# Projections spread over head 0, a rebuilt router chain, and ten number stores placed behind the leading pair's later round

### What does this kernel compute?

```python
k_nope, v = _mla_decompress(ckv_keys, w_ukv)          # ckv @ w_ukv, 4 heads
att = _mla_attend(q_nope, q_rope, k_nope, kr_keys, v)  # softmax per head
out = jnp.concatenate([conv_out, att], axis=-1) @ w_out
...
x = x + gt1 * _rmsnorm(out, g_post1)
h = _rmsnorm(x, g_pre2) * (1.0 + sc2) + sh2
# router: best of 4 groups, then the best 2 of its 8 experts
g_top, g_idx = lax.top_k(softmax(h @ w_rg + b_rg), 1)
e_top, e_idx = lax.top_k(softmax(e_sel), 2)
e_w = e_top / sum(e_top) * g_top
for e in range(32):
    out = out + gates[:, e:e+1] * ((silu(h @ w_gate[e]) * (h @ w_up[e])) @ w_down[e])
x = x + gt2 * _rmsnorm(out, g_post2)
```

### What was edited?

The key and value projections are spread between the score and turning steps of head 0, and the wait for the copies to end and for the state's store to land is gone. The convolution half of P0 stands ahead of O3. The blocks' order behind the output projection is another; the last block's norm works in halves on ACT and DVE; the additions of GpSimd go into a fused DVE instruction. The router product sums two halves in two column groups of PE. The number products move from DVE to ACT, and some copies and steps of the places are gone or stand later. The first gathered rows are turned and copied in halves. On GpSimd, `first_rounds` waits for the leading pair's later round and scatters its result, then stores the ten numbers and reads the lists back; before, the numbers came first.

```diff
+POST = ["P0", "P1", "ht0", "P2", "rt0", "ht1", "P3", "rl0", "rt1", "ht2", "P4", "rl1", "rt2", "rl2", "ht3", "rt3", "rl3",
+        "ht4", "rt4", "rl4"]
+BETWEEN = (("rl1", "rt2"), ("rl2", "ht3", "rt3", "rl3"))
...
 def head_groups(h):
     names = []
+    if h == 0:
+        names += ["k0", "k1"]
     if h < H:
         names += [f"S{h * NT}", f"S{h * NT + 1}"]
     if h:
         names += [f"T{(h - 1) * NT + 2}", f"T{(h - 1) * NT + 3}"]
+    else:
+        names += ["v0", "v1"]
     if h < H:
         names += [f"S{h * NT + 2}", f"S{h * NT + 3}"]
+    if h == 0:
+        names += ["v2", "v3"]
+    if h < H:
+        names.append(f"S{h * NT + 4}")
     if h:
+        names += ["P0"] if h == H else []
         names.append(f"O{h - 1}")
+    else:
+        names += ["v4", "v5", "k2", "k3"]
     if h < H:
-        names += [f"S{h * NT + 4}", f"T{h * NT}", f"T{h * NT + 1}", f"T{h * NT + 4}"]
+        names += [f"T{h * NT}", f"T{h * NT + 1}", f"T{h * NT + 4}"]
     return names
...
-    names += ["state"] + [f"k{h}" for h in range(H)] + [f"v{t}" for t in range(KT)]
+    names.append("state")
     for h in range(H + 1):
         names += head_groups(h)
-    return names + POST + ["pos", "table0", "table1"]
+    return names + POST[1:] + ["pos", "table0", "table1"]
...
-            landed(sp, "v5")
+            landed(sp, "k3")
...
-            gp.wait_ge(b2_in, 32)
-            for b in range(NT - 1):
-                gp.wait_ge(h2m_ready, b + 1)
-                gp.tensor_tensor(h2[:, b % 2, :], h2[:, b % 2, :], b2[:, min(b, 1), :], ALU.add).then_inc(h2_ready, 1)
...
-                    scatter_ids()
-                    later_ids()
-                elif 1 < pair < PAIRS - 2:
-                    gp.wait_ge(e_tr, pair + 1)
-                    gather(xg[:, s, :], idg[:, 0, pair + 2:pair + 3], xg_in[s])
-                more_rounds(pair, n)
+                    first_rounds(n)
+                else:
+                    if 1 < pair < PAIRS - 2:
+                        gp.wait_ge(e_tr, pair + 1)
+                        gather(xg[:, s, :], idg[:, 0, pair + 2:pair + 3], xg_in[s])
+                    more_rounds(pair, n)
...
+            def rows_of_round(r, pair, at):
+                gp.wait_ge(r_tr, at - 1)
+                gp.tensor_copy(idx[:, 0:1], flat_idg[:, bass.ds(r * PAIRS + pair, 1)])
+                gp.drain()
+                gather(xg_more, idx[:, 0:1], r_xg)
+            def round_out(r, pair, at):
+                gp.wait_ge(r_ys, at + 1)
+                gp.tensor_copy(idx[:, 1:2], flat_ids[:, bass.ds(r * PAIRS + pair, 1)])
+                gp.drain()
+                scatter(ys_more, idx[:, 1:2], r_st)
+                gp.wait_ge(r_st, 16 * at)
+                gp.sem_inc(r_free, 1)
+            def first_rounds(n):
+                with gp.If(n > 0):
+                    gp.wait_ge(r_ys, 2)
+                    scatter(ys_more, ids[:, 1, 0:1], r_st)
+                scatter_ids()
+                later_ids()
+                with gp.If(n > 0):
+                    gp.wait_ge(r_st, 16)
+                    gp.sem_inc(r_free, 1)
+                    with gp.Fori(1, n + 1) as r:
+                        at = gp.snap(r + 0)
+                        with gp.If(r > 1):
+                            rows_of_round(r, 0, at)
+                            round_out(r, 0, at)
+                gp.sem_inc(r_pair, 1)
...
-                            gp.wait_ge(r_tr, at - 1)
-                            gp.tensor_copy(idx[:, 0:1], flat_idg[:, bass.ds(r * PAIRS + pair, 1)])
-                            gp.drain()
-                            gather(xg_more, idx[:, 0:1], r_xg)
-                        gp.wait_ge(r_ys, at + 1)
-                        gp.tensor_copy(idx[:, 1:2], flat_ids[:, bass.ds(r * PAIRS + pair, 1)])
-                        gp.drain()
-                        scatter(ys_more, idx[:, 1:2], r_st)
-                        gp.wait_ge(r_st, 16 * at)
-                        gp.sem_inc(r_free, 1)
+                            rows_of_round(r, pair, at)
+                        round_out(r, pair, at)
...
-            for h in range(H):
-                name = f"k{h}"
-                landed(act, name)
-                act.activation(kn[:, h, TP + PAST:], pp(name)[:, 0:TS], ACT.Copy)
-                free(act.activation(kn[:, h, 0:TP + PAST], pp(name)[:, 512:512 + TP + PAST], ACT.Copy), name)
-            for t in range(KT):
-                name = f"v{t}"
-                landed(act, name)
-                free(act.activation(vv[:, t, :], pp(name)[:, 0:512], ACT.Copy), name)
-            act.drain().then_inc(proj_act, 1)
-            act.wait_ge(state_out, 32)
...
+                    if kind == "P":
+                        continue
+                    if kind == "k":
+                        landed(act, name)
+                        act.activation(kn[:, n, TP + PAST:], g[:, 0:TS], ACT.Copy)
+                        free(act.activation(kn[:, n, 0:TP + PAST], g[:, 512:512 + TP + PAST], ACT.Copy), name)
+                    elif kind == "v":
+                        landed(act, name)
+                        free(act.activation(vv[:, n, :], g[:, 0:512], ACT.Copy), name)
...
+                    act.activation(lg[0:G + E], pp(name)[0:G + E, 0:P], ACT.Identity, bias=rbias[:])
+                    free(act.activation(lg[DR:], pp(name)[DR:DR + G + E, 0:P], ACT.Copy), name)
...
+                if name == f"P{NT - 1}":
+                    half = h2T[1].rearrange("p k t -> p (k t)")[:, 0:512]
+                    landed(act, "rt1")
+                    act.wait_ge(p_half, 1)
+                    act.activation(half, pp(name)[:, 0:512], ACT.Square, accum_out=stat[:, 0, b:b + 1]).then_inc(pss, 1)
                     landed(act, name)
-                    if b:
-                        act.wait_ge(x1_ready, b)
+                    act.wait_ge(pss, NT)
+                    act.activation(half, pp(name)[:, 512:], ACT.Square, accum_out=stat[:, 3, b:b + 1]).then_inc(pss, 1)
+                    act.wait_ge(rest_ready, 1)
+                    act.wait_ge(pss, NT + 1)
+                    act.activation(stat[:, 5, b:b + 1], stat[:, 3, b:b + 1], ACT.Sqrt, bias=stat[:, 1, b:b + 1], scale=1.0 / D).then_inc(psd, 1)
+                    for other in BETWEEN[0]:
+                        read_out(other)
+                    act.wait_ge(x1_ready, NT)
+                    act.activation(po[:, 0:512], x[:, b, 0:512], ACT.Square, accum_out=stat[:, 0, b:b + 1]).then_inc(xss, 1)
+                    act.wait_ge(x1_ready, NT + 1)
+                    act.activation(po[:, 512:], x[:, b, 512:], ACT.Square, accum_out=stat[:, 6, b:b + 1]).then_inc(xss, 1)
+                    act.wait_ge(x_rest, 1)
+                    act.wait_ge(xss, NT + 1)
+                    act.activation(stat[:, 7, b:b + 1], stat[:, 6, b:b + 1], ACT.Sqrt, bias=stat[:, 1, b:b + 1], scale=1.0 / D).then_inc(xsd, 1)
+                    for other in BETWEEN[1]:
+                        read_out(other)
+                    act.wait_ge(h2_ready, NT)
...
+            for c, hit in enumerate(chosen):
+                act.wait_ge(oh_ready, c + 1)
+                for b in range(NT):
+                    act.activation(number[:, c, b, 0, :], hit[:, b, :], ACT.Copy, scale=cst[:, C_HI + c * NT + b:C_HI + c * NT + b + 1])
+                act.activation(number[:, c, :, 1, :], hit, ACT.Copy, scale=cst[:, C_LO:C_LO + 1]).then_inc(number_ready, 1)
...
+            act.wait_ge(t_half, 1)
+            columns_out(xT[:, 0, 0:KD // 2], ps[:, 6:7, :], D // 2).then_inc(xT_half, 1)
             act.wait_ge(e_tr, 1)
-            columns_out(xT[:, 0], ps[:, 6:8, :], D).then_inc(e_xT, 1)
+            columns_out(xT[:, 0, KD // 2:], ps[:, 7:8, :], D // 2).then_inc(e_xT, 1)
...
+            def second_norm(b):
+                v = min(b, 1)
+                if b >= 2:
+                    dve.wait_ge(h2_st[b % 2], 16 * (b // 2))
+                    landed(dve, f"ht{b - 2}")
+                dve.tensor_tensor(h2[:, b % 2, :], x[:, b, :], a2[:, v, :], ALU.mult)
+                if b < NT - 1:
                     dve.wait_ge(xss, b + 1)
                     dve.tensor_scalar(stat[:, 4, b:b + 1], stat[:, 6, b:b + 1], 1.0 / D, EPS, ALU.mult, ALU.add).then_inc(xvar, 1)
+                dve.wait_ge(xsd, b + 1)
+                dve.reciprocal(stat[:, 7, b:b + 1], stat[:, 7, b:b + 1])
+                dve.drain()
+                dve.scalar_tensor_tensor(h2[:, b % 2, :], h2[:, b % 2, :], stat[:, 7, b:b + 1], b2[:, v, :], ALU.mult, ALU.add).then_inc(h2_ready, 1)
+            for b in range(NT - 1):
+                name = f"P{b}"
+                dve.wait_ge(pss, b + 1)
+                dve.tensor_scalar(stat[:, 4, b:b + 1], stat[:, 3, b:b + 1], 1.0 / D, EPS, ALU.mult, ALU.add).then_inc(pvar, 1)
+                dve.wait_ge(psd, b + 1)
+                dve.reciprocal(stat[:, 5, b:b + 1], stat[:, 5, b:b + 1])
+                dve.drain()
```

(177 more changed lines are left out.)

36 lines of the change are left out of this document (10 added, 26 removed).

### What did one profiled run look like?

The page is one execution under the profiler, slowest core; times in us unless marked ns, Lnnn a source line. Parts: engine busy times, 40 slices in busy tenths (PEclk is TensorE's granted clock), DMA queues, the critical chain, the costliest instruction groups (busy, mean ns, idle before and its releaser), DMA issues.

```text
span 692.6 us, 9338 instructions
## 1 busy us (share of the span) xinstructions
PE 581.2 (84%) x3734; PEld 338.6 (49%) x3734; DVE 264.4 (38%) x455; ACT 150.9 (22%) x301; POOL 81.0 (12%) x100
## 2 busy tenths in 40 slices
PE   0899999999999979989999748896989989987610
PEld 0766566555555445544445646452555555554300
DVE  2415999999634144421322381100011111110017
ACT  3320000012415344431222411100010010010125
POOL 5000001300000000000211016220211211210001
PEclk9999999999999989999999959997999999999965
DMA  9999944000005830018121882799999999999969
GB/s 332 349 382 403 412 175 171 14 0 1 1 0 213 314 150 1 1 36 328 61 109 74 342 342 57 264 419 392 398 421 422 425 421 424 422 424 425 384 231 269
DMA packets 47635, 173.33 MB, mean 250 GB/s; under 512 B 5738, under 2 KB 12235, under 8 KB 35290
## 3 DMA queue, kind: packets, MB, share of 16 engines
q1 hardware_dynamic: 39856, 158.47, 57.2%
q0 software_dynamic: 6448, 12.54, 5.6%
q10 hardware_dynamic: 1274, 1.52, 0.6%
HBM read 162.79 MB, written 17.06 MB: 260 GB/s over the span
## 4 chain that ended last, share of the span: by engine, by line
PE 61%; DMA 16%; issue 5%; DVE 5%; ACT 4%; SPq 3%; PEld 3%; POOL 2%; DVEq 1%; ACTq 1%; POOLq 0%; PEldq 0%
PE ps L1365 13%; PE ps L1696 10%; PE ps L1631 10%; PE ps L1712 6%; DMA arena<-in_w_down 5%; PE ps L1370 4%; PE ps L1366 4%; PE ps L1567 3%; PE ps L1599 3%; DMA arena<-in_w_ada 2%; SPq L480 2%; PE ps L1383 2%; DMA arena<-y_d 2%; DMA x<-in_x_sample 2%; PE ps L1552 1%
## 5 line engine op out<-in xcount | busy, mean ns | idle before, releaser
L1696 PE MATMUL ps<-arena 128*64 128x256 f32 x992 | 110.6, 380 | 9.6 <-DMA arena<-in_w_gate 4.1
L1365 PE MATMUL ps<-arena 128*128 128x512 f32 x216 | 111.1, 596 | 0.7 <-issue 0.6
L1696 PEld LDWEIGHTS ps<-arena 128*64 128x64 f32 x992 | 71.5, 137 | 51.8 <-issue 12.1
L1074 DVE SCALAR_TENSOR_TENSOR arena<-arena 128x655 f32<-128x655 f32 x116 | 95.8, 903 | 0.4 <-issue 0.2
L1370 PE MATMUL ps<-cst,arena 128*128 128x128 f32 (+2 forms) x349 | 53.9, 302 | 32.2 <-DVE arena L1013 17.2
L1712 PE MATMUL ps<-arena 128*64 128x512 f32 x256 | 61.3, 623 | 15.8 <-ACT arena L944 15.0
L1631 PE MATMUL ps<-arena 128*128 128x512 f32 x160 | 69.2, 593 | 0.9 <-ACT arena L896 0.9
L1370 PEld LDWEIGHTS ps<-cst,arena 128*128 128x128 f32 (+2 forms) x349 | 45.1, 180 | 44.5 <-issue 31.4
L1366 PEld LDWEIGHTS ps<-arena 128*128 128x128 f32 x216 | 41.0, 190 | 51.6 <-issue 51.6
L1326 DVE COPY arena<-ps 128x1024 f32<-128x1024 f32 x15 | 18.4, 1224 | 89.7 <-PE ps L1712 89.7
L1631 PEld LDWEIGHTS ps<-arena 128*128 128x128 f32 x160 | 30.2, 190 | 37.9 <-issue 37.9
(11 more groups left out here) (269 smaller groups left out, 604.3 us busy)
## 6 DMA issues: line engine op xcount, KB each, us to landing
arena<-in_w_up SPq DMA_DIRECT2D x15, 2048.0 KB, 21.2
arena<-in_w_down SPq DMA_DIRECT2D x15, 2048.0 KB, 19.6
arena<-in_w_gate SPq DMA_DIRECT2D x14, 2048.0 KB, 16.7
arena<-in_w_ada SPq DMA_DIRECT2D x12, 2048.0 KB, 13.6
arena<-y_d SPq DMA_DIRECT2D x10, 512.0 KB, 7.2
arena<-in_w_out SPq DMA_DIRECT2D x1, 4096.0 KB, 12.7
arena<-ada_d SPq DMA_DIRECT2D x8, 512.0 KB, 8.3
x<-in_w_gate SPq DMA_DIRECT2D x2, 2048.0 KB, 26.3
```

Of the source, the lines that this page charges most:

```text
L1074: ins = dve.scalar_tensor_tensor(dst, src, w, dst, ALU.mult, ALU.add)
L1365: mm(pp(name)[:, 0:TS], lhs(k), rhs_s(k), start=k == 0, stop=k == steps - 1)
L1696: last = mm(ps[a:a + ROWS, s, n * FE:(n + 1) * FE], src[:, k, a:a + ROWS], w[:, j, k * FE:(k + 1) * FE], start=k == 0, stop=k == KD - 1)
```

### How fast was the old version?

| | us |
|---|---|
| median of 3 runs | 694.12 |
| lowest to highest | 691.72 to 696.69 |
| the profiled execution's own time | 694.46 |
| span of its profile | 692.6 |
| PE busy, share of the span | 581.2, 84% |
| DVE busy, share of the span | 264.4, 38% |
| ACT busy, share of the span | 150.9, 22% |
| POOL busy, share of the span | 81.0, 12% |

### Faster or slower?

| | before | after |
|---|---|---|
| median, us (15 runs each, same chip) | 692.99 | 698.18 |
| lowest to highest | 691.19 to 697.53 | 694.26 to 701.54 |
| the profiled execution's own time, us | 694.46 | 698.79 |
| span of its profile, us | 692.6 | 696.9 |
| PE busy, us | 581.2 | 575.9 |

The account below looks back on a forecast made before the run. PE with waits on vector chains bounds the kernel up to the first expert pair, then the stream of expert weights. Gains of about 14.5 us less a loss of about 10 gave net 4.5: 689.5 us, range 681 to 698.

Parts of the forecast that it names:

- The loss, the step that failed: GpSimd's ten number stores behind the first gather: meeting the full weight stream, they add some 2 us before the fourth pair's gather.
- GpSimd's series: GpSimd's work from number stores to fourth pair's gather: 21 us later, less about 13 no longer in it, plus some 2.
- The loss, the step that held: At the fourth pair's gather: PE waits the extra 10 us, no place is freed, and the weight stream empties by about 10.
- The gain, 14.5 forecast: Ahead of the first gather: projections 6.5, convolution half 1.5, router stretch 7.5 less 1.5, halved columns 0.5; about 14.5 us.
- that term: Before the last output block: projections filling PE's softmax waits 6.5 us, convolution half 1.5, less 1.5 for router work ahead.
- The router term: Last output block to first gather, 30.4 us: halved squares, fused adds, paired router matmuls, ACT number products, fewer copies take 7.5.
- The last 0.5 us: First gathered rows, turned and copied in halves: the halved columns were to give 0.5 us.
- The prediction's way to the other side: Stores land much slower under the stream, clock falls after the stop: loss 20 us, gains 11, 703 us; slower by over 1%: 0.10.

### Why was the prediction wrong?

The forecast was 689.5 us, faster by 4.5 us from gains of 14.5 and a loss of 10. The kernel became slower by 4.9 us (ratio 1.0071), just outside the range of 681 to 698.

**The cause.** The order on GpSimd costs 14.5 us and all else in the change gains 9.6: with the ten number stores and their reading back put ahead of the round's scatter again, and everything else kept, the kernel took 685.75 us, 0.9862 of the kernel before, where the whole change took 698.18, 1.0071 of it. The kernel before took 692.99 us beside the one and 695.27 beside the other, so the ratios count; each is known to 0.2 to 0.4%, and the differences below to some 3 us. The new order alone in the old kernel made it 8.6 us slower, 702.74 us.

**The loss, the step that failed.** The prediction let the stores under the full stream lengthen GpSimd's series by some 2 us, and put what they do to the stream of weights at nothing. With the stores in place but not read back, so that GpSimd is hardly held, the kernel took 691.47 us; without them 684.76. The difference of ratios is 7.1 us, all in the stream: from 440 to 460 it moved 243 GB/s instead of 396. Put back into the stretch where no weights are loading, the same stores cost nothing that can be told (spans of 682.8 with them and 682.9 without, medians of 685.75 and 684.76 us).

**The loss, the step that held.** The prediction said that the later gather stops PE, that no place is freed meanwhile and that the stream of weights runs empty, for 10 us. It did: PE waits 19.56 us instead of 5.93, and the stream drops to 29 GB/s between 485 and 490. With the fourth pair's gather alone moved ahead of the stores the kernel took 691.49 us, 8.9 us less by the ratios, and with the reading back alone left out 9.5 us less. So of the 14.5 us about 9 are the hold on the gather and the rest, 5.6 to 7.1, the stores under the stream (the spans of the single profiled executions put the two at about 7 each).

That the hold came out near 10 is partly luck, since two errors met. The series was counted as 21 us for the later start, less 13 saved, plus 2 for stores in a full stream. Measured from the copy's start to the gather, it is 37.2 us for 22.2, so 15.0 longer: 23.0 for the later start, less 13.8, plus 5.8 (from the first store to the lists' last step 32.3 us instead of 26.5). The 2 us were the weak figure: the wait for the stores' landing behind the last issue went from 6.3 to 10.4, and the read from 5.4 to 7.2. And the prediction took all of the stop as lost to the stream, but the loads already issued went on under it: from 460 to 500 the stream moved 357 GB/s instead of 424, which is 6.3 us. The series' 15.0 us must not be set against the 14.5 lost; that they are close is chance.

**The gain, 14.5 forecast, 8.7 measured at the later round's copy.** For the projections, the early half of the first output block and the block order, 6.5 net was said; the last block came 7.4 us earlier, so that term held. The router term failed too: 7.5 us were forecast out of the 30.4 between the last block and the first gather, and 2.0 came (28.35 remain). In the profiled executions of the four kernels that keep this front and change only GpSimd's order or stores, 29.0 to 29.2 remain, so it is 1.2 to 2.0. The prediction didn't divide its 7.5. In parts, with the traces of both kernels:

- From the last block to the end of its second norm: 8.9 to 6.1 us, a gain of 2.8, from the halved squares and the fused adds.
- From there to the first routing instruction on DVE: 7.0 to 8.4 us, a loss of 1.4 (9.1 to 9.3 us in the four others). PE's waits come earlier, and the granted clock, 1.00 until 400 before, is now at the lower of its two levels (1.2 of 2.4 GHz) from about 382 on. The last block's router matmuls take 1.93 us; at the higher level the new form takes 1.07, as the block before it shows. With PE kept busy by unread matmuls the clock stayed at 1.00 and the stretch from the last block to the gather was 3.0 us shorter, so the clock's part in this loss is shown.
- From there to the gather: 14.5 to 13.85, a gain of 0.65, the same to 0.02 in the four others. The number products that moved to ACT had been running on DVE while PE made the positions. Without them DVE waits: it sits idle for 0.83 us for that same matmul. Most of the rows that left DVE were not time on the path.

**The last 0.5 us.** Halving the first gathered rows was to give 0.5. From the first gather to the later round's copy it is 29.8 us instead of 29.1, and 28.8 to 29.4 in the four others, so no gain can be told. The first rows' turning met the low clock (1.97 us instead of 1.58), and so did the first gate matmuls (8.04 us instead of 7.13).

**What was left out on the gain's side.** Taking the round's list column directly saved 4.5 us of GpSimd's time ahead of its scatter (0.88 us from the lists to the scatter, with the old order and the rest of the change, instead of 5.4). That helps to explain why all but the order gains 9.6 us at the end, though the copy starts only 8.7 us earlier: with the old order PE doesn't wait for the fourth pair's rows, where it waited 5.93 us before. No run took the direct column alone. In the new order it saves nothing that can be seen, since the scatter stands ahead of the lists.

The prediction's way to the other side had the direction: slower stores and a fallen clock, gains of 11, a loss of 20 and 703 us. Gains and loss came out at 9.6 and 14.5. The stores did land slower, and the clock did fall under the stop (0.50 from 465 to 485); what the fallen clock cost there no run shows.

### What carries over to other kernels?

Small scattered stores belong where the weights' stream has its gap: here ten stores of 128 numbers cost nothing measurable in the gap and about 7 us in the full stream, though their own packets took 1.2% of the engines. The bytes and the busy share of small transfers don't give their price; look at the GB/s of what runs beside them. Before an order on a queue is changed, write down when each transfer will land in the new order and what it will meet there. Rows that a change removes count as gain only where nothing else ran beneath them, and a gain ahead of a transfer can be lost again if the DMA engines are still full when it is issued.

### What did the runs show that I had not expected?

- Packets of weights took 1.05 us instead of 0.29 in the engines while as many packets of 4-byte stores ran beside them (450 to 455), and 2.55 instead of 0.38 in a stretch in which no packet of a store is counted (440 to 445), with the stores issued but not landed. The weights issued from 439 on landed late for it: from issue to landing the first three took 15.3, 19.2 and 21.5 us, and 9.5, 12.3 and 14.4 without the stores.
- A stop of PE of 13.92 us cost the stream nothing where a pair more had been computed ahead of it (420 GB/s through the stop), while one of 19.56 us let it run dry.
- Holding the clock at 1.00 through the router with unread matmuls shortened it by 3.0 us, and counted from the last block the first gate matmuls ended no earlier (44.0 us for 43.0): the first gather met 409 GB/s of weights and landed after 7.1 us instead of 4.6, PE idled for it and the clock fell.
